# First and last w2 loads of the experts in quarters, later sums of the second modulation, and an earlier shift sum of the router

### What does this kernel compute?

```python
# second block
cond = silu(c)
mod = cond @ w_ada[l] + b_ada[l]
sh1, sc1, g1, sh2, sc2, g2 = split(mod[:, None, :], 6, axis=-1)
...
mix = rms_norm(mix.reshape(b, s, 16, 64), out_norm_w...).reshape(b, s, 1024)
x = x + g1 * (mix @ w_out[l])
h2 = rms_norm(x, norm2_w[l]) * (1 + sc2) + sh2
x = x + g2 * hier_moe(h2, w_group, b_group, w_expert, b_expert, w1, w3, w2)

def hier_moe(...):            # 64 experts, top group, then top 2 in it
    g_prob = softmax(xt @ w_group + b_group)
    e_logits = xt @ w_expert + b_expert
    ...
    def expert_block(xb, e):  # w1, w3: 1024 x 512, w2: 512 x 1024
        return (silu(xb @ w1[e]) * (xb @ w3[e])) @ w2[e]
```

### What does the change do?

Four parts are joined.

1. In the first round the four w2 loads are split in four quarters each. Each quarter goes into the part of the w1 slots that two of the eight w1 chunks have just left (`first_free`). The gather of that round is split too: chunks 0 to 5 come ahead, 6 and 7 with the expert counts come behind the first two w1 chunks. The w2 products wait for one quarter at a time.
2. The last pair of rounds is written out behind the loop. In its last round w2 is loaded in quarters (all issued at the same place as before) and used quarter by quarter. The product with the gate, the mixing and the addition to x go by halves of the columns, and the store is four pieces, each issued when its part of x is done.
3. The sums of the second modulation alternate between two buffers, and TensorE's and VectorE's steps on a finished sum come one pair of units later.
4. The sum of the shift over the router's weights (`wsum_done`) is placed ahead of the transposes of the mixed heads, which it followed.

```diff
--- before.py
+++ after.py
@@ -99,6 +99,7 @@
         xn = sb("xn", TI * D)
         modt = sb("modt", W5)
         mod2p = sb("mod2p", W5)
+        mod2b = [mod2p, modt]
         grow = sb("grow", 3 * D)
         Pb = sb("Pb", 2 * 384)
         R = sb("R", 384)
@@ -210,6 +211,9 @@
         ring_in = [sem(f"ring_in{s}") for s in range(RING)]
         mring_in = [sem(f"mring_in{s}") for s in range(2 * ITEMS)]
         mring_free = sem("mring_free")
+        first_in = [sem(f"first_in{j}") for j in range(3)]
+        last_in = [sem(f"last_in{j}") for j in range(3)]
+        first_free, t_y, t_ye = sem("first_free"), sem("t_y"), sem("t_ye")
         (ld_id, ld_cst, ld_x, ld_rowsA, ld_rowsB, ld_rows1, ld_small, ld_grow, ld_bias, st_bias, ld_cw, st_out) = [
             sem(n) for n in ("ld_id", "ld_cst", "ld_x", "ld_rowsA", "ld_rowsB", "ld_rows1", "ld_small", "ld_grow",
                              "ld_bias", "st_bias", "ld_cw", "st_out")]
@@ -374,6 +378,12 @@
                 src = w.rearrange("o (p r) n -> p (o r n)", p=P)
                 sp.dma_start(mslot(q), src).then_inc(mring_in[q], 16)
 
+            def load_quarter(half, e, expert, j, signal):
+
+                q = group_of(half, 2)[0][e]
+                src = w2[expert:expert + 1].rearrange("o (p r) n -> p r (o n)", p=P)[:, j, :]
+                sp.dma_start(mslot(q)[:, j * D:(j + 1) * D], src).then_inc(signal if j < 3 else mring_in[q], 16)
+
             out_of_arena = [(att_ok, 2), (cp_p, 1)]
             first = [[read_by[NCH - 4]], [read_by[NCH - 3]], out_of_arena, [], [],
                      [read_by[NCH - 2]], [read_by[NCH - 1]], [(r_lg, 2)]]
@@ -382,19 +392,32 @@
                     for sem_, value in first[4 * g + e]:
                         sp.wait_ge(sem_, value)
                     load(0, g, e, e)
-            for n in range(2, 2 * GROUPS):
+            for j in range(4):
+                if j < 3:
+                    sp.wait_ge(first_free, j + 1)
+                else:
+                    sp.wait_ge(mring_free, 1)
+                for e in range(ITEMS):
+                    load_quarter(0, e, e, j, first_in[j] if j < 3 else None)
+            for n in range(3, 2 * GROUPS):
                 sp.wait_ge(mring_free, n - 1)
                 for e in range(ITEMS):
                     load(n // GROUPS, n % GROUPS, e, ITEMS * (n // GROUPS) + e)
 
-            def pair(k, ex):
+            def pair(k, ex, last=False):
                 for n in range(2 * GROUPS):
                     sp.wait_ge(mring_free, k * (2 * GROUPS) + (n - 1))
+                    if last and n == 2 * GROUPS - 1:
+                        for j in range(4):
+                            for e in range(ITEMS):
+                                load_quarter(1, e, ex[ITEMS + e], j, last_in[j] if j < 3 else None)
+                        continue
                     for e in range(ITEMS):
                         load(n // GROUPS, n % GROUPS, e, ex[ITEMS * (n // GROUPS) + e])
 
-            with sp.Fori(1, PAIRS) as k:
+            with sp.Fori(1, PAIRS - 1) as k:
                 pair(k, [k * (2 * ITEMS) + e for e in range(2 * ITEMS)])
+            pair(PAIRS - 1, [(PAIRS - 1) * (2 * ITEMS) + e for e in range(2 * ITEMS)], last=True)
             sp.wait_ge(ids_ok, 1)
             n_over = sp.value_load(ids[0:1, 16:17], min_val=0, max_val=16)
             with sp.If(n_over > 0):
@@ -402,9 +425,15 @@
                     pair(k, [sp.value_load(ids[0:1, bass.ds((k - PAIRS) * (2 * ITEMS) + e, 1)], min_val=0, max_val=NE - 1)
                              for e in range(2 * ITEMS)])
                 sp.wait_ge(m_cbf, ROUNDS)
-            sp.wait_ge(m_cbf, MAIN)
-            sp.dma_start(out[0].rearrange("(i p) d -> p i d", p=P), x3).then_inc(st_out, 16)
-            sp.wait_ge(st_out, 16)
+            out3 = out[0].rearrange("(i p) d -> p i d", p=P)
+            for m in range(4):
+                n, i = m // 2, m % 2
+                if m < 3:
+                    sp.wait_ge(m_ch, MAIN * 6 - 2 + m)
+                else:
+                    sp.wait_ge(m_cbf, MAIN)
+                sp.dma_start(out3[:, i, n * W5:(n + 1) * W5], x3[:, i, n * W5:(n + 1) * W5]).then_inc(st_out, 16)
+            sp.wait_ge(st_out, 64)
 
 
         @block.tensor
@@ -502,17 +531,18 @@
             def mod2_out(q):
 
                 misc_bank()
+                part = mod2b[q % 2 if q < MODQ else 0]
                 pe.wait_ge(mod2_sum, q + 1)
                 if q in (4, 5, 10, 11):
-                    mm = pe.matmul(ps[:, 7, :], cc(C_ONE), mod2p[:], start=True, stop=True)
+                    mm = pe.matmul(ps[:, 7, :], cc(C_ONE), part[:], start=True, stop=True)
                 elif 6 <= q < 10:
                     lo = 64 * (q % 2)
                     for c in range(DC):
-                        mm = pe.matmul(ps[lo:lo + 64, 7, c:c + 1], mod2p[:, c::DC], cst[:, C_ONE:C_ONE + 1],
+                        mm = pe.matmul(ps[lo:lo + 64, 7, c:c + 1], part[:, c::DC], cst[:, C_ONE:C_ONE + 1],
                                        start=True, stop=True)
                 else:
                     for m in range(4):
-                        mm = pe.matmul(ps[:, 7, m:m + 1], mod2p[:, m * P:(m + 1) * P], cst[:, C_ONE:C_ONE + 1],
+                        mm = pe.matmul(ps[:, 7, m:m + 1], part[:, m * P:(m + 1) * P], cst[:, C_ONE:C_ONE + 1],
                                        start=True, stop=True)
                 mm.then_inc(misc_done, 1)
 
@@ -643,10 +673,8 @@
                 if u == 0:
                     pe.wait_ge(ld_small, 16 * 11)
                     f_logits()
-                if u % 2 == 1 and 3 <= u < 3 + 2 * MODQ:
-                    if u == 3:
-                        pe.wait_ge(ld_cst, 16)
-                    mod2_out(u // 2 - 1)
+                if u % 2 == 1 and 5 <= u < 5 + 2 * MODQ:
+                    mod2_out(u // 2 - 2)
                 if u in (4, 6, 8, 10):
                     stick_scores(u // 2 - 2)
                 if u in (16, 18, 20, 22):
@@ -852,6 +880,12 @@
                                            start=False, stop=False, skip_group_check=True)
                     mm.then_inc(cp_p, 1)
 
+            pe.wait_ge(misc_free, misc[0])
+            pe.wait_ge(wsh_ok, 1)
+            for c in range(DC):
+                mm = pe.matmul(ps[:, 7, 144:216], cc(C_ONE), wrs[:, c * 72:(c + 1) * 72], start=c == 0, stop=c == DC - 1)
+            mm.then_inc(wsum_done, 1)
+
             for half, bank in ((1, 2), (0, 5)):
                 for i in range(TI):
                     pe.wait_ge(xn_done, 7 + 2 * (1 - half) + i)
@@ -878,11 +912,6 @@
                                    wrs[:, c * 72:(c + 1) * 72], start=c == 0, stop=c == DC - 1, skip_group_check=True)
                 return mm
 
-            pe.wait_ge(misc_free, misc[0])
-            pe.wait_ge(wsh_ok, 1)
-            for c in range(DC):
-                mm = pe.matmul(ps[:, 7, 144:216], cc(C_ONE), wrs[:, c * 72:(c + 1) * 72], start=c == 0, stop=c == DC - 1)
-            mm.then_inc(wsum_done, 1)
             for i in range(TI):
                 pe.wait_ge(hta_done, 7 + i)
                 pe.wait_ge(htv_done, 7 + i)
@@ -937,17 +966,19 @@
                 pe.matmul(ps[0:1, 3, 66:82], cst[0:64, C_ONE:C_ONE + 1], cmpi[0:64, 0:16], start=True,
                           stop=True).then_inc(r_it, 1)
 
-            def round_(k, half, first=False):
+            def round_(k, half, first=False, last=False):
                 it = k * 2 + half
                 pe.wait_ge(m_sel, it + 1)
-                for c in range(DC):
-                    for i in range(TI):
-                        mm = pe.matmul(ps[:, 4 + c // 2, (c % 2) * P:(c % 2 + 1) * P],
-                                       xn3[:, i, c * P:(c + 1) * P], sel3[:, i, :], start=i == 0, stop=i == 1)
-                    if c % 4 == 3:
-                        mm.then_inc(m_d, 1)
-                if first:
-                    expert_counts()
+
+                def gather(c0, c1):
+                    for c in range(c0, c1):
+                        for i in range(TI):
+                            mm = pe.matmul(ps[:, 4 + c // 2, (c % 2) * P:(c % 2 + 1) * P],
+                                           xn3[:, i, c * P:(c + 1) * P], sel3[:, i, :], start=i == 0, stop=i == 1)
+                        if c % 4 == 3:
+                            mm.then_inc(m_d, 1)
+
+                gather(0, 6 if first else DC)
                 for g in range(2):
                     slots, fill = group_of(half, g)
                     if g == 1:
@@ -960,6 +991,9 @@
                     for q in slots:
                         pe.wait_ge(mring_in[q], landed(k, fill))
                     for c in range(DC):
+                        if first and g == 0 and c == 2:
+                            gather(6, DC)
+                            expert_counts()
                         if g == 0 and c % 4 == 0:
                             pe.wait_ge(m_xa, it * 2 + (1 + c // 4))
```

(51 more changed lines are left out.)

### Where does the old version spend its time?

The page is one execution under the profiler, slowest core; times in us unless marked ns, Lnnn a source line. Parts: engine busy times, 40 slices in busy tenths (PEclk is TensorE's granted clock), DMA queues, the critical chain, the costliest instruction groups (busy, mean ns, idle before and its releaser), DMA issues.

```text
span 1502.2 us, 14450 instructions
## 1 busy us (share of the span) xinstructions
PE 1052.4 (70%) x5797; PEld 516.4 (34%) x5797; DVE 466.8 (31%) x949; ACT 166.4 (11%) x408; POOL 55.2 (4%) x86
## 2 busy tenths in 40 slices
PE   5999999998999876664656645645646556566464
PEld 2767655344455542221212212212212122122121
DVE  1255477443364543211202112112112122121121
ACT  0132122011221220000000000000000000000000
POOL 3000211002001000000000000000000000000000
PEclk8999999999998897887878878878878788788688
DMA  9946665655723746999999999999999999999994
GB/s 337 379 168 224 224 224 212 235 93 180 254 82 113 288 168 277 428 429 425 429 428 428 429 428 429 429 428 428 428 428 430 428 428 429 428 429 428 429 427 179
DMA packets 78746, 506.61 MB, mean 337 GB/s; under 512 B 5159, under 2 KB 10559, under 8 KB 54005
## 3 DMA queue, kind: packets, MB, share of 16 engines
q1 hardware_dynamic: 75120, 496.22, 80.5%
q0 software_dynamic: 3520, 9.86, 2.8%
q10 hardware_dynamic: 68, 0.02, 0.0%
HBM read 502.58 MB, written 3.51 MB: 337 GB/s over the span
## 4 chain that ended last, share of the span: by engine, by line
PE 48%; DMA 44%; DVE 4%; SPq 2%; issue 1%; ACT 1%; DVEq 0%
DMA flex<-in_w_dram 26%; DMA arena<-in_w_dram 16%; PE ps L490 15%; PE ps L967 9%; PE ps L987 6%; PE ps L479 5%; DMA ring<-in_w_in_dram 2%; SPq L375 2%; PE ps L945 1%; PE ps L994 1%; PE ps L728 1%; DMA x_sb<-in_x_dram 1%; PE ps L442 1%; PE ps L610 1%; PE ps L511 1%
## 5 line engine op out<-in xcount | busy, mean ns | idle before, releaser
L967 PE MATMUL ps<-ring,arena 128*32 128x512 f32 x1024 | 257.9, 662 | 99.7 <-DMA arena<-in_w_dram 97.6
L967 PE MATMUL ps<-arena 128*32 128x512 f32 x768 | 257.5, 662 | 91.4 <-DMA flex<-in_w_dram 90.4
L490 PE MATMUL ps<-ring,flex 128*128 128x512 f32 (+1 forms) x496 | 223.6, 606 | 5.2 <-DMA ring<-in_w_in_dram 5.2
L987 PE MATMUL ps<-ring,arena 128*32 128x512 f32 x512 | 145.5, 733 | 74.1 <-DMA arena<-in_w_dram 74.1
L987 PE MATMUL ps<-arena 128*32 128x512 f32 x384 | 145.3, 732 | 72.1 <-DMA flex<-in_w_dram 72.1
L490 PEld LDWEIGHTS ps<-ring,flex 128*128 128x128 f32 x496 | 96.3, 199 | 113.4 <-issue 106.2
L967 PE MATMUL ps<-flex,arena 128*32 128x512 f32 x256 | 128.3, 660 | 0.0
L967 PEld LDWEIGHTS ps<-ring,arena 128*32 128x32 f32 x1024 | 66.4, 121 | 179.6 <-issue 175.4
L967 PEld LDWEIGHTS ps<-arena 128*32 128x32 f32 x768 | 60.3, 121 | 169.8 <-issue 163.5
L1924 DVE TENSOR_TENSOR arena<-ps,grow 128x1024 f32<-128x1024 f32 x16 | 19.6, 1225 | 291.4 <-PE ps L987 291.4
L479 PE MATMUL ps<-flex,ring 128*128 128x256 f32 x384 | 91.4, 397 | 3.5 <-ACT flex L1044 3.5
(11 more groups left out here) (368 smaller groups left out, 1020.7 us busy)
## 6 DMA issues: line engine op xcount, KB each, us to landing
ring<-in_w_dram SPq DMA_DIRECT2D x96, 2048.0 KB, 19.7
arena<-in_w_dram SPq DMA_DIRECT2D x72, 2048.0 KB, 23.9
flex<-in_w_dram SPq DMA_DIRECT2D x24, 2048.0 KB, 28.7
ring<-in_w_ada_dram SPq DMA_DIRECT2D x18, 2048.0 KB, 9.0
ring<-in_w_in_dram SPq DMA_DIRECT2D x17, 2048.0 KB, 10.4
ring<-in_w_out_dram SPq DMA_DIRECT2D x4, 2048.0 KB, 10.0
bias_dram<-arena POOLq DMA_DIRECT2D x1, 2112.0 KB, 45.4
ring<-in_w_o_sb_dram SPq DMA_DIRECT2D x1, 2048.0 KB, 10.0
```

The costliest lines, as they stand in the source:

```text
L490: mm = pe.matmul(ps[:, b, 0:n], lhs3[:, c, i * P:(i + 1) * P], rhs[:, c, :], start=c == 0, stop=c == kc_ - 1, skip_group_check=True)
L967: mm = pe.matmul(ps[32 * e:32 * e + 32, g, :], xe3[:, c, 32 * e:32 * e + 32], mslot(slots[e])[:, c * W5:(c + 1) * W5], start=c == 0, stop= ...
L987: mm = pe.matmul(ps[32 * e:32 * e + 32, 2 + n, :], actT3[:, j, 32 * e:32 * e + 32], mslot(slots[e])[:, o:o + W5], start=j == 0, stop=j == ...
```

### How fast was the old version?

| what | value |
|---|---|
| time, median of 3 runs | 1500.97 us (1500.91 to 1506.48) |
| profiled execution | 1504.05 us, span 1502.2 us |
| TensorE matmul busy | 1052.4 us (70%) |
| VectorE busy | 466.8 us (31%) |
| ScalarE busy | 166.4 us (11%) |
| read from HBM | 502.58 MB |
| mean rate over the span | 337 GB/s |
| mean granted clock | 0.857 |
| load of 2 MB in an arena slot, issue to landing | 23.9 us median |

### Did it help?

Change in run time: -1.2%.

| | before | after |
|---|---|---|
| median | 1503.72 us (1500.91 to 1506.74, 4 runs) | 1485.70 us (1482.28 to 1488.89, 4 runs) |
| ratio after / before | | 0.9877, 95% interval 0.9855 to 0.9898 |
| profiled execution, span | 1502.2 us | 1480.5 us |

The ratio is a fall of 18.5 us (15.3 to 21.8). The first three executions before are those whose median, 1500.97 us, stands in the profile before; the fourth took 1506.74 us.

The account below looks back on a forecast made before the run. From about 575 us to the last weight load, expert-weight transfer was taken to bound the kernel, TensorE before, a serial tail after. Gains 5.9 + 7 + 2 + 1.7 + 1.2 = 17.8 us gave 1483.2 us (1478.0 to 1489.0).

Parts of the forecast that it names:

- The start of the stream: First w2 loads: quartered, they start some 6.9 us earlier, less 1 us estimated for 4 KB packets: 5.9 us gained.
- The tail: Behind the last landing: 7 us less with quartered w2, 1 us for packets taken off; store 2 us less.
- half of the product with the gate: Behind the last landing: half of ye, which took 1.24 us whole, was to remain there.
- The shift sum: Router's shift sum, 3.32 us, goes into an idle gap, but copies it hid then show: 1.7 us gained.
- The later sums: Second modulation's sums, ahead of the stream: remove a wait of 1.7 us; with VectorE's order changed, 1.2 us counted.
- The way to a slower kernel: Both quartered groups take twice their 19.6 us, both ends' gains go: near 1510 us; chance of slower 0.02.

### Why was the prediction right in its sum, and where its steps missed?

The forecast was 1483.2 us, a fall of 17.8 us from 1500.97 us; the kernel took 1485.70 us against 1503.72 us, a ratio of 0.9877 and so a fall of 18.5 us. It said that the stream of expert weights, full from 575 us on, sets the end, that TensorE sets the pace ahead of it, and a serial tail behind it. That mechanism holds; two of its terms were too small, one was summed wrongly, and the total is near partly by luck.

The main cause of the measured fall lies at the two ends of the stream of weights for the 64 experts. In between the load queue is full, at 428 GB/s, and sets the pace. At the start the first w2 loads now go out 7.37 us behind the selection of tokens in place of 13.87 us, and at the end 7.75 us of products and additions follow the last landing in place of 14.82 us, and 4.81 us of store in place of 6.88 us. With the first w2 group alone in quarters the kernel took 7.5 us less (5.0 to 9.9), and with the last round alone changed 9.3 us less (6.0 to 12.5). The two parts ahead of the stream gave 2.3 us (0.1 to 4.5) and 4.2 us (2.1 to 6.3). The four add up to 23.3 us, more than the 18.5 us (15.3 to 21.8) of the joint kernel, by less than their intervals together leave open. By the traces, which carry no such interval but leave out what the kernels do not touch, the four give 5.44 + 8.97 + 2.59 + 3.08 = 20.1 us and the joint kernel 21.7 - 1.7 = 20.0 us. That these agree to 0.1 us is chance, as single terms of both differ by 1 to 2 us with TensorE's clock.

**The start of the stream: right.** It was predicted that the first load could go out 6.9 us earlier, less 1 us for the finer packets, 5.9 us in all. Counted from the selection of tokens it went out 6.50 us earlier; with this part alone the last landing came 5.4 us earlier. With the same quarters issued only behind the whole w1 group the time was 1.7 us longer (0.8 less to 4.2 more), so it is the early issue that counts. The rates of the queue tell the price of the quarters: a group of 8.39 MB takes 19.6 us at 428 GB/s, 20.9 us at the 402 GB/s of the first quartered group and 20.5 us at the 409 GB/s of the last, so 1.3 and 0.9 us. By the traces the stream from first issue to last landing took 0.95 us longer with the first group alone in quarters, and 1.33 us with the last, where the kernels with neither lie within 0.4 us of the one before. A quarter load is smaller (512 KB) and has smaller packets (4 KB), and no run parts the two. The page "DMA: Bandwidth & Descriptors" of the Trainium skill, in its section "Bandwidth", advises to batch transfers to 1 MiB or more to get 75% of the peak or more. Loads of 512 KB back to back in one queue kept 402 GB/s here, 94% of the 428 GB/s that loads of 2 MB reached, so in a full queue smaller loads cost little.

**The tail: right in mechanism, its sum wrong by 0.7 us.** Predicted were 7 us less, with 1 us for packets taken off, and 2 us for the store. But the terms it names give less: 9.02 + 1.24 + 3.71 + 0.69 = 14.66 us stood behind the landing, 2.3 + 0.62 + 3.71 + 0.69 = 7.32 us were to remain, and less 1 us that is 6.3 us. With the last round changed alone it was 8.97 us by the trace, store included (9 us predicted, 8.3 us by its terms). One term was mis-sized the other way: half of the product with the gate was to remain, and none of it did. The quartered load carries most of the gain: with whole loads and only the halves and the four stores kept, the kernel took 3.0 us less (0.9 to 5.1). In the joint kernel the tail was 1.4 us longer than alone, because the 16 products of the last quarter took 3.32 us and not 1.92 us. TensorE by the timeline, its first product behind the last landing (in brackets the idle time ahead), in the kernel before, in the joint kernel and with the last round alone:

```profile
1480.50 1.03 PE L987 MATMUL ps<-arena 128*32 128x512 f32 x1 [9.49 <-DMA flex<-in_w_dram]
```

```profile
1467.94 1.03 PE L1026 MATMUL ps<-arena 128*32 128x512 f32 x1 [3.18 <-DMA flex<-in_w_dram]
```

```profile
1484.18 0.59 PE L1017 MATMUL ps<-arena 128*32 128x512 f32 x1 [2.80 <-DMA flex<-in_w_dram]
```

The windows of the joint kernel there:

```profile
1467.00:1468.00 1.00, 0.06 (x4) 0.09 (x8) 0.00 (x0) 0.00 (x0) 0.00 (x0) 0.69 0.02 8
1468.00:1470.00 2.00, 2.00 (x12) 0.59 (x16) 0.07 (x1) 0.00 (x0) 0.00 (x0) 0.50 0.00 0
```

The clock fell to 0.50 (1.2 GHz) at the end of 3.18 us without a product. With the last round alone TensorE was idle for 2.80 us, and the granted clock stayed at 1.00. This is no loss against the kernel before, whose 64 products also began at 0.50, behind 9.49 us without a product. That the clock stayed up with the last round alone was luck of some 1.4 us.

**The shift sum: mis-sized.** Moving the router's shift sum ahead of the transposes was put at 1.7 us, on the thought that copies behind the transposes would fill half of the freed 3.32 us. They showed with 0.38 us. With this part alone the selection of tokens came 3.08 us nearer to the transposes, 3.48 us in the joint kernel, and the time fell by 4.2 us.

**The later sums: mis-sized.** Taking the sums of the second modulation one pair of units later was put at 1.2 us, from a wait of TensorE of 1.7 us on VectorE. The wait had a second price. The chain of the kernel before, and of the kernel after at the same place:

```profile
106.20 3.37 DVE arena L1395
109.59 0.69 DVE arena L1509
110.28 0.68 DVE mod2p L1447
...
112.55 0.76 DVE mod2p L1447
113.45 1.02 PE ps L515 x8
114.47 5.25 PE ps L479 x16
```

```profile
109.11 0.79 PE ps L545 x8
109.90 3.56 PE ps L508 x16
```

VectorE comes to the second half of the sum only behind a reciprocal of 3.37 us, and TensorE ran its next products slowly behind the wait: 16 of L479 took 5.25 us, where the same group takes 3.65 us elsewhere. The granted clock of 110 to 120 us was 0.83 before, and 1.00 after and with this part alone. So the wait cost 1.7 + 1.6 us. New waits of 1.0 us come back, and the part alone gained 2.59 us by the trace. The joint kernel gained 4.28 us in that stage. Between 190 and 290 us the kernel before has two groups of eight projection products that ran slow (5.13 and 5.01 us in place of some 3.5), the one with the part alone has two as well (5.01 and 4.70 us), and the joint one has one (4.82 us). That the clock dipped once less accounts for about 1.5 us; why it did is open.

**What the sum hid.** The two parts ahead of the stream were predicted at 2.9 us and gave 5.7 us alone and 7.6 us in the joint profile. The stream and the tail together were predicted at 14.9 us and gave 3.21 + 7.07 + 2.07 = 12.35 us in the joint profile, 14.4 us alone. The misses are of opposite sign, so the sum was nearer than its terms: that is luck. Of the 3.29 us that the joint kernel gives back between first issue and last landing, the two quartered groups alone account for 0.95 + 1.33 = 2.3 us. The rest is likely to be the end of the stream, where the engines of the queue run out one by one. The last three microseconds went at 242, 111 and 70 GB/s in the joint kernel, at 238, 82 and 25 GB/s with the last round alone, and at 229, 131 and 16 GB/s before. This is read from the windows and was not isolated.

**The way to a slower kernel: wrongly priced, and not taken.** If both quartered groups had taken twice their 19.6 us, the time would have been near 1537 us by the prediction's own terms (1500.97 + 39.2 - 1.7 - 1.2), and not near 1510 us. They took 20.9 and 20.5 us.

**What the profiled spans alone would have told wrongly.** 1.7 us of the 21.7 us between the spans lie ahead of all that was changed. The chain row of the same 96 products in the kernel after and in the one with only the sums changed (22.51 us before):

```profile
53.03 20.82 PE ps L508 x96
```

```profile
55.02 23.68 PE ps L494 x96
```

### What carries over to other kernels?

Where one stream of loads sets the time, ask what its first load behind the ramp waits for and what still has to run behind its last byte: splitting just these two loads, so that a buffer is refilled as it is read and used as it lands, brought, with finer steps behind the last byte, 12 us in the joint trace; about 1 us of slower loads at each end is already taken off. A short wait of TensorE costs more than its length if slow products follow it (here 3.3 us for a wait of 1.7 us), so size it by the products behind it too. Compare two traces by stages with marks between them, and look first at a stage that the change cannot have touched.

### What did the runs show of the hardware that was not expected?

- The same kernel gave between 1500.38 and 1507.08 us in 37 executions on two chips. Part of this is likely to lie in the first 80 us: 96 float32 products took from 20.82 to 23.68 us, and their end fell between 73.85 and 78.70 us, in eight profiles of kernels with the same products up to there. From 56 to 60 us the granted clock was 0.50 to 0.59 in the four slowest and 1.00 in the two fastest.
- Loads of 512 KB with packets of 4 KB, in place of 2 MB with 16 KB, lowered the rate of a full queue by 4 to 6% (402 and 409 GB/s against 428).
- TensorE's granted clock fell from 1.00 to 0.50 ahead of the last quarter behind 3.18 us without a product in one kernel, and stayed at 1.00 behind 2.80 us in another; the same 16 products took 3.32 and 1.92 us.
- The store's last piece of 256 KB left 4.8 to 5.1 us from the last addition to the end of the span, where one store of 1 MB left 6.9 to 7.0 us.
